# Work moved from VectorE to ScalarE ahead of attention, and 64-row products alternated between the column halves

### Which function is being tuned?

```python
def second_block(...):
    for l in range(2):
        x = x + 0.5 * g1 * swiglu(modulate(rms_norm(x)), w_ff1_in[l], w_ff1_out[l])
        z = modulate(rms_norm(x)) @ w_in[l]
        z_a, z_b, z_c = split_cols(z, ...)
        mixed = concat([rwkv7_mixer(z_a), mla_mixer(z_b), retention_mixer(z_c)]) @ w_out[l]
        x = x + g2 * mixed
        x = x + 0.5 * g3 * swiglu(modulate(rms_norm(x)), w_ff2_in[l], w_ff2_out[l])

# rwkv7_mixer, 4 heads of 64, both directions (the kernel does it in two chunks of 128 tokens)
new = state * w_t - (state . kk_t) (x) kka_t + v_t (x) k_t ;  y_t = new . r_t
# mla_mixer, 8 heads, 64 + 32 query and key channels, 64 value channels
q_pe, k_pe = rotary(q_pe), rotary(kpe)      # k_pe is shared by all heads
p = softmax((q_nope . k_nope + q_pe . k_pe) * scale) ;  o = p @ v
# retention_mixer, 4 heads of 64
scores = (q . k) * exp(log_gamma * distance) ;  y = scores @ v     # distance ahead or behind
```

### Which lines change?

The inverted blocks leave VectorE by one transpose in place of four, and ScalarE copies them into the tiles `z`. ScalarE also takes the copy of the shared key rows and the first half of the decay exponents; the second half and the exponentials move into the rounds of the inversion. The four query swaps get a bank each, two before input pair 10 and two behind it, and each pair of query tiles is finished before the next. The values of two heads are taken in one go, with the products alternating between output rows 0 to 63 and 64 to 127; carrying the state, retention's values and the reads of the chunks alternate the same way.

```diff
+        swap_bank = lambda p: ps[(5, 6, 3, 4)[p]]
...
-            for p in range(4):
-                if p < 2:
-                    pe.wait_ge(k_out, 3 + p)
-                else:
-                    pe.wait_ge(by_sin, p - 1)
-                pe.matmul(ps[5 + p % 2][0:96, 0:2 * T], cst["swap_mla"][0:96, 0:96], b["q"][:, 2 * p:2 * p + 2],
+            def swap_q(p):
+                pe.wait_ge(*((k_out, 3), (k_out, 4), (value_out, 1), (value_out, 2))[p])
+                pe.matmul(swap_bank(p)[0:96, 0:2 * T], cst["swap_mla"][0:96, 0:96], b["q"][:, 2 * p:2 * p + 2],
                           start=True, stop=True).then_inc(q_swapped, 1)
+
+            swap_q(0)
+            swap_q(1)
             in_pair(10)
+            swap_q(2)
+            swap_q(3)
             beside_last(pe)
             in_pair(11)
...
+            sc.wait_ge(kpe_raised, 1)
+            sc.activation(b["k"][HEAD:96], ps[7][HEAD:96, 0:T].unsqueeze(1).broadcast_to([32, 8, T]), ACT.Copy)\
+                .then_inc(kpe_out, 1)
+            sc.wait_ge(substituted, 1)
+            sc.wait_ge(cleared, 3)
+            for q in range(4):
+                part = slice(32 * q, 32 * q + 32)
+                sc.activation(b["z"][part, :, :, part],
+                              flat_blocks[part].rearrange("p (t o g j) -> p o g j t", o=2, g=4, j=4)[:, 0], ACT.Copy)\
+                    .then_inc(z_out, 1)
+            sc.wait_ge(small_here, 32)
+            sc.wait_ge(lg_made, 1)
+            for h in range(4):
+                sc.activation(decay[h], cst["ahead"], ACT.Identity, scale=lg[:, h:h + 1]).then_inc(spread_ahead, 1)
             pair_out(10)
-            for h in range(4):
-                sc.wait_ge(spread, 2 * h + 2)
-                sc.activation(decay[h], decay[h], ACT.Exp).then_inc(decayed, 1)
             beside_last(sc)
             pair_out(11)
...
-            ve.wait_ge(cleared, 3)
-            for q in range(4):
-                part = slice(32 * q, 32 * q + 32)
-                ve.transpose(b["z_twice"][part, part, :, 0:16],
-                             x_blocks[part].rearrange("p s t -> p t s")).then_inc(substituted, 1)
-            ve.wait_ge(lg_made, 1)
-            link(ve.tensor_scalar(lg, lg, -1.0, None, MUL))
-            ve.wait_ge(small_here, 32)
-            for h in range(4):
-                ve.tensor_scalar(decay[h], cst["ahead"], lg[:, h:h + 1], None, MUL).then_inc(spread, 1)
-                ve.wait_ge(spread, 2 * h + 1)
-                ve.scalar_tensor_tensor(decay[h], cst["behind"], lg[:, 4 + h:5 + h], decay[h], MUL, ADD).then_inc(spread, 1)
-            ve.wait_ge(kpe_raised, 1)
-            ve.tensor_copy(b["k"][HEAD:96], ps[7][HEAD:96, 0:T].unsqueeze(1).broadcast_to([32, 8, T]))
+            ve.transpose(flat_blocks, x_blocks.rearrange("p s t -> p t s")).then_inc(substituted, 1)
             wide = lambda x: x.unsqueeze(1).broadcast_to([96, 2, T])
             for p in range(4):
                 tiles = slice(2 * p, 2 * p + 2)
                 ve.wait_ge(q_swapped, p + 1)
-                ve.tensor_tensor(b["turned"][:, tiles], ps[5 + p % 2][0:96].rearrange("p (a b) -> p a b", b=T),
+                ve.tensor_tensor(b["turned"][:, tiles], swap_bank(p)[0:96].rearrange("p (a b) -> p a b", b=T),
                                  wide(tables[0:96, 1, 1]), MUL).then_inc(by_sin, 1)
                 ve.tensor_tensor(b["q"][:, tiles], b["q"][:, tiles], wide(tables[0:96, 1, 0]), MUL).then_inc(by_cos, 1)
-            for p in range(4):
-                tiles = slice(2 * p, 2 * p + 2)
                 ve.wait_ge(by_sin, p + 1)
                 ve.wait_ge(by_cos, p + 1)
                 ve.tensor_tensor(b["q"][:, tiles], b["q"][:, tiles], b["turned"][:, tiles], ADD).then_inc(q_ready, 1)
...
-        probT = ring[:, mark + 12 * T:mark + 16 * T].rearrange("p (a b c) -> p a b c", a=2, b=NT)
+        probT = ring[:, mark + 12 * T:mark + 20 * T].rearrange("p (a b c) -> p a b c", a=4, b=NT)
...
-        score_bank = lambda u: ps[(0, 3, 1, 2)[u % 4]]
+        score_bank = lambda u: ps[(0, 1, 3, 2)[u % 4]]
         turn_bank = lambda u: ps[4 + u % 2]
-        mix_bank = lambda h: ps[6 + h % 2]
+        mix_bank = lambda p: ps[6 + p % 2]
...
-                pe.wait_ge(*((enter.in_out, 10), (enter.value_out, NT), (enter.in_out, 11), (enter.in_out, 12))[u])
+                pe.wait_ge(*((enter.in_out, 10), (enter.in_out, 11), (enter.by_sin, 3), (enter.in_out, 12))[u])
...
-            pe.wait_ge(enter.by_sin, 4)
+            pe.wait_ge(enter.by_sin, 2)
+            pe.wait_ge(enter.kpe_out, 1)
...
-            def values(h):
-                pe.wait_ge(copied, 2 * h + 2)
-                if h >= 2:
-                    pe.wait_ge(stored, h - 1)
+            def values(p):
+                pe.wait_ge(copied, 4 * p + 4)
+                if p >= 2:
+                    pe.wait_ge(stored, p - 1)
                 else:
-                    pe.wait_ge(by_sin, h + 1)
+                    pe.wait_ge(by_sin, p + 1)
                 for j in range(NT):
-                    mm = pe.matmul(mix_bank(h)[head_rows(h), 0:T], b["l_values"][:, j, h * HEAD:(h + 1) * HEAD],
-                                   probT[:, h % 2, j], start=j == 0, stop=j == NT - 1)
-                mm.then_inc(mixed, 1)
+                    for h in (2 * p, 2 * p + 1):
+                        mm = pe.matmul(mix_bank(p)[head_rows(h), 0:T], b["l_values"][:, j, h * HEAD:(h + 1) * HEAD],
+                                       probT[:, h % 4, j], start=j == 0, stop=j == NT - 1)
+                        if j == NT - 1:
+                            mm.then_inc(mixed, 1)
...
-                if u >= 6 and u % 2 == 0:
-                    values((u - 6) // 2)
+                if u >= 8 and u % 4 == 0:
+                    values((u - 8) // 4)
...
-                    pe.wait_ge(enter.substituted, 4)
+                    pe.wait_ge(enter.z_out, 4)
...
-                for half in range(2):
-                    for pair in range(2):
-                        ch = slice(pair * P + half * HEAD, pair * P + half * HEAD + HEAD)
-                        o = ps[3 + d][rows_of(half), pair * HEAD:(pair + 1) * HEAD]
-                        pe.matmul(o, tok[:, 0, d, ch], v_tok[:, n, head(half, pair)], start=True, stop=False)
-                        mm = pe.matmul(o, tok[:, 1, d, ch], neg_p[:, 2 * d + n, 2 * half + pair], start=False, stop=True)
-                mm.then_inc(carried, 1)
+                for pair in range(2):
+                    for m in range(2):
+                        for half in range(2):
+                            ch = slice(pair * P + half * HEAD, pair * P + half * HEAD + HEAD)
+                            o = ps[3 + d][rows_of(half), pair * HEAD:(pair + 1) * HEAD]
+                            seen = (v_tok[:, n, head(half, pair)], neg_p[:, 2 * d + n, 2 * half + pair])[m]
+                            mm = pe.matmul(o, tok[:, m, d, ch], seen, start=m == 0, stop=m == 1)
+                            if pair == m == 1:
+                                mm.then_inc(carried, 1)
...
-            def ret_values_of(h):
-                pe.wait_ge(weighted, h + 1)
+            def ret_values_of(p):
+                pe.wait_ge(weighted, 2 * p + 2)
                 for t in range(NT):
-                    mm = pe.matmul(ps[3 + h // 2][rows_of(h % 2), T:2 * T], ret_values[:, t, h * HEAD:(h + 1) * HEAD],
-                                   score[:, h, t], start=t == 0, stop=t == NT - 1)
-                mm.then_inc(ret_mixed, 1)
+                    for h in (2 * p, 2 * p + 1):
+                        pe.matmul(ps[3 + p][rows_of(h % 2), T:2 * T], ret_values[:, t, h * HEAD:(h + 1) * HEAD],
+                                  score[:, h, t], start=t == 0, stop=t == NT - 1).then_inc(ret_mixed, 1)
 
             def read_chunks(n):
-                for half in range(2):
-                    for pair in range(2):
-                        o = read_bank(n, half)[rows_of(half), pair * P:(pair + 1) * P]
-                        for d in range(2):
-                            g, j = 2 * d + n, 2 * half + pair
-                            pe.matmul(o, v_tok[:, n, head(half, pair)], bkT[:, g, j], start=pair == d == 0, stop=False,
-                                      skip_group_check=True)
-                            pe.matmul(o, neg_p[:, g, j], bbT[:, g, j], start=False, stop=False, skip_group_check=True)
+                for pair in range(2):
+                    for d in range(2):
+                        for half in range(2):
+                            o = read_bank(n, half)[rows_of(half), pair * P:(pair + 1) * P]
+                            pe.matmul(o, v_tok[:, n, head(half, pair)], bkT[:, 2 * d + n, 2 * half + pair],
+                                      start=pair == d == 0, stop=False, skip_group_check=True)
+                        for half in range(2):
+                            o = read_bank(n, half)[rows_of(half), pair * P:(pair + 1) * P]
```

(66 more changed lines are left out.)

### What does the profiler show before the change?

One profiled execution on the slowest core, in us unless ns is written; L12 is line 12 of the kernel. 1 busy time (PEld: TensorE's weight loads), 2 busy tenths in 40 slices (PEclk: granted clock), 3 DMA queues, 4 the chain that ended last, 5 costly groups with the idle time before them and its releaser, 6 DMA issues. The chain is left out here.

```text
span 2769.8 us, 29357 instructions
## 1 busy us (share of the span) xinstructions
PE 2321.4 (84%) x12064; PEld 1598.8 (58%) x12064; DVE 846.0 (31%) x1584; ACT 380.2 (14%) x854; POOL 6.1 (0%) x11
## 2 busy tenths in 40 slices
PE   8997877566556665666899998999999999899998
PEld 5863752111111111111788885888888888588887
DVE  5345641010000010000543267431034415843001
ACT  2123020000000000000200134210010004231000
POOL 0000000000000000000000000000000000000000
PEclk9997989888887788788999999999999999999999
DMA  9710769999999999999986321086458833105430
GB/s 384 297 73 1 278 262 427 427 427 428 428 428 428 428 428 428 428 427 426 390 302 230 129 84 61 1 335 260 150 209 305 292 128 114 42 21 228 152 122 16
DMA packets 74908, 721.63 MB, mean 261 GB/s; under 512 B 8624, under 2 KB 11696, under 8 KB 13232
## 3 DMA queue, kind: packets, MB, share of 16 engines
q1 hardware_dynamic: 74800, 720.09, 64.4%
HBM read 719.01 MB, written 1.05 MB: 260 GB/s over the span
## 5 line engine op out<-in xcount | busy, mean ns | idle before, releaser
L1543 PE MATMUL bank<-pool 128*128 128x256 f32 x2720 | 596.6, 381 | 6.2 <-ACT pool L1470 6.2
L1543 PEld LDWEIGHTS bank<-pool 128*128 128x128 f32 x2720 | 517.8, 191 | 80.9 <-issue 12.3
L1134 PE MATMUL bank<-pool,moe_x_cur 128*32 128x512 f32 x1792 | 266.5, 731 | 137.7 <-DMA pool<-in_w_expert 137.3
L1575 PE MATMUL bank<-trunk_proj,pool 128*128 128x256 f32 x1408 | 306.4, 380 | 0.0
L1575 PEld LDWEIGHTS bank<-trunk_proj,pool 128*128 128x128 f32 x1408 | 267.1, 190 | 36.0 <-issue 0.8
L1134 PEld LDWEIGHTS bank<-pool,moe_x_cur 128*32 128x32 f32 x1792 | 55.0, 122 | 332.4 <-DMA pool<-in_w_expert 224.2
L1150 PE MATMUL bank<-pool,moe_hidT 128*32 128x512 f32 x896 | 150.3, 807 | 82.6 <-DMA pool<-in_w_expert 75.2
L1761 PE MATMUL bank<-pool 128*128 128x256 f32 x672 | 150.1, 384 | 0.0
L1302 DVE TENSOR_TENSOR moe_hid<-bank,moe_silu 128x512 f32<-128x512 f32 x16 | 11.1, 692 | 448.0 <-ACT moe_silu L1258 448.0
L1761 PEld LDWEIGHTS bank<-pool 128*128 128x128 f32 x672 | 129.4, 193 | 21.4 <-issue 3.8
L1150 PEld LDWEIGHTS bank<-pool,moe_hidT 128*32 128x32 f32 x896 | 29.0, 132 | 183.7 <-DMA pool<-in_w_expert 117.0
(11 more groups left out here) (585 smaller groups left out, 2223.1 us busy)
## 6 DMA issues: line engine op xcount, KB each, us to landing
pool<-in_w_expert SPq DMA_DIRECT2D x168, 2048.0 KB, 35.6
pool<-in_w_ff SPq DMA_DIRECT2D x132, 1024.0 KB, 7.0
pool<-in_w_ada SPq DMA_DIRECT2D x66, 1024.0 KB, 7.1
moe_more<-in_w_expert SPq DMA_DIRECT2D x24, 2048.0 KB, 36.0
pool<-in_w_in SPq DMA_DIRECT2D x40, 1024.0 KB, 4.8
pool<-in_w_mod SPq DMA_DIRECT2D x24, 1024.0 KB, 8.0
pool<-in_w_out SPq DMA_DIRECT2D x10, 1024.0 KB, 10.0
pool<-in_small SPq DMA_DIRECT2D x2, 2560.0 KB, 13.2
```

The source lines that it names most:

```text
L1134: mm = pe.matmul(ps[b][quarter[g], :], x_cur[:, u], w[:, b, g], start=u == 0, stop=u == up_panels - 1)
L1543: mm = pe.matmul(self.ps[p % 3][:, j * T:(j + 1) * T], w[:, j * KD + k], self.hT[:, k], start=k == 0, stop=k == KD - 1)
L1575: mm = pe.matmul(self.ps[3 + q % 2][:, 0:T], w, x[:, k], start=k == 0, stop=k == nk - 1)
```

### How fast was the old version?

| what | value |
| --- | --- |
| time, median of three | 2772.48 us (2771.59 to 2773.01) |
| profiled execution | 2771.85 us, span 2769.8 us |
| PE, PEld busy | 2321.4 us (84%), 1598.8 us (58%) |
| DVE, ACT busy | 846.0 us (31%), 380.2 us (14%) |
| PE's wait for DVE at the third query swap, first layer | 11.13 us, until 1686.31 |
| input pair 9, first layer: 32 product records | 7.07 us, from 1655.16 |
| PE's wait at the third query swap, second layer | 11.11 us, until 2397.82 |
| first attention score of the main loop, by layer | 1704.17, 2414.92 |
| DVE: eight passes for the decay exponents, first layer | 1678.41 to 1683.23 |
| DVE: copy of the shared key rows, 32x2048 | 2.29 us |

### What was expected?

The prediction took TensorE's wait for VectorE's queue as the limit where the change acts. Its terms summed to 18.3 us less per layer, 36 us for both, giving 2736 us, range 2723 to 2748 us.

### Did it help?

Change in run time: -1.1%.

| | before | after |
| --- | --- | --- |
| median | 2772.64 us (2771.59 to 2773.01, 4 runs) | 2740.99 us (2737.93 to 2745.46, 4 runs) |
| profiled execution, span | 2771.85, 2769.8 us | 2739.52, 2737.5 us |
| busy PE, DVE, ACT | 2321.4, 846.0, 380.2 us | 2306.7, 823.1, 397.2 us |

The ratio is 0.9888 with a 95% interval of 0.9871 to 0.9905: 31.6 us less, between 26 and 36.

What follows compares the result with a forecast made beforehand.

Steps and rivals of the forecast that it cites:

- four terms: Per layer: 15.5 us less before attention's scores, 2.5 less in final reads, 1.8 less in attention, 1.5 more in inversion's last rounds.
- The main cause: Before the third query swap TensorE waits 11.13 us for VectorE's queue; moving most of that work to idle ScalarE removes it.
- The same stretch, its size: From the second query swap to attention's scores: third score near 1688.3 instead of 1704.17, about 15.5 us less per layer.
- two swaps 0.9: In the new order, the two query swaps behind the input products were taken to need 0.9 us.
- Attention, the step that failed: In attention, values of two heads at once save some 0.4 us per head, counted as 1.8 us per layer.
- nearly as busy: In attention ScalarE was said to be nearly as busy as TensorE, so only 1.8 us per layer was counted.
- fits: Before attention's scores, ScalarE's copies and VectorE's sums were said to fit by their lengths in the new order's time.
- The final reads: In the final reads, alternating products of 64 output rows between column halves saves about 2.5 us per layer.
- The price in the inversion's rounds: In the inversion's last rounds, an extra table load and four exponentials cost 1.5 us per layer.
- The way to a slower kernel: ScalarE's four strided block copies and wide key copy run several times longer, scores come 16 us later; kernel near 2778 us.

### Why was the prediction right, and where it missed?

I forecast 2736 us, 36 us less; measured were 2740.99 us, 31.6 us less. The main cause of the gain is that VectorE's work was moved to ScalarE: with that alone the kernel took 27.2 us less. The direction, this cause and most of the size held; of the four terms one had the wrong sign. A layer is told here in five stretches: up to attention (from VectorE's first transpose of the inverted blocks to the first score of attention's main loop), attention, the rounds of the inversion, the chunk steps of RWKV, and the final reads with the norms.

- **The main cause.** The prediction said that VectorE's queue (four transposes, decay exponents, a key row copy) keeps TensorE waiting 11.1 us for the third query swap, and that moving it to an idle ScalarE frees the path. That is so: with the moved work alone the kernel took 2745.88 us, 27.2 us less, and the stretch up to attention fell from 34.88 to 20.86 us. The transposes themselves fell from 8.88 us to 1.98. Some 3.2 of those 14 us are clock, not wait: before, behind its idle 11 us, TensorE had a granted clock of 0.50 until past 1692, in which the last two query swaps took 3.5 us and input pair 10 took 8.47; without the idle time they take 1.7 and 7.07. The window of the kernel before:

```profile
1688.00:1692.00 4.00, 4.00 (x9) 2.35 (x8) 3.26 (x7) 0.00 (x0) 0.00 (x0) 0.50 0.00 0
```

- **The same stretch, its size.** Forecast 15.5 us per layer, measured 14.5 and 13.7. I followed the new order in the trace of before and had two readings wrong. I took 1674.2 for the end of the second query swap, where only the first one ends; the four records from 1673.30 take 1.72 us, so the second ends at 1675.0. And I took "two swaps 0.9" for the third and fourth, which took 1.72 (1681.68 to 1683.40), four records of 0.43 each. Together that is 1.6 us; the main loop's first score came at 1689.43, only 1.1 us behind my 1688.3, since the stage began 0.2 us earlier and the other steps were a little shorter. (1704.17 less 1688.3 would have been 15.9; I put 15.5.) The second layer gained less because before it lost less to the clock: its input pair 10 took 7.71 us and the stretch 34.10. The new order was also not needed for it: taken alone it saved 16.6 us, but on top of the moved work it shortened the stretch by only 0.5 us (20.88 to 20.37).
- **Attention, the step that failed.** Forecast 1.8 us less per layer; measured 0.4 and 0.7 us more. The reason given, that a pair of heads would hold TensorE for the time of one, was right: with the alternated 64-row products alone attention took 20.36 us in place of 22.41. (That ScalarE is "nearly as busy" was not: it was busy for 15.83 of the 22.41 us, TensorE for 20.80.) What I left out came from the other parts. ScalarE's work "fits", but its table load of 1.28 us for the exponentials no longer ends before it is needed: it waits for VectorE's first maximum of the scores, which the new order puts behind the passes of the last two query swaps. With both the moved work and the new order, and the values taken head by head as before, attention took 23.31 us at full clock against 22.41, 0.9 more. And TensorE's granted clock fell in attention's first units, to 0.53 from 1697.5 to 1701, where it had stayed at 1.00 before. By these figures attention without that fall would take 20.36 + 0.90 = 21.3 us, an estimate, so the fall cost 1.5 us in the first layer and 1.8 in the second (22.80 and 23.11 less 21.3). Kernels in which only one of the two layers had the fall put it near that: 21.76 against 20.37 us with the new order left out, 24.58 against 23.31 with the values by head. The length of the fall alone does not give its price: in the first layer 3.5 us at 0.53 give away 1.6 us, but in the second 6.5 us at about half would give away 3.2, and there TensorE's idle time in attention was 0.9 us shorter.
- **The final reads.** Forecast 2.5 us less per layer, measured 2.6 (29.02 to 26.39 us), 2.6 in the second layer too. With alternation alone it was 2.8 and 2.9, which keeps it apart from everything else.
- **Carrying the state** was not counted; the chunk steps gained 0.5 us in each layer, in every kernel with the alternated products and in no other.
- **The price in the inversion's rounds.** Forecast 1.5 us per layer, measured 0.7 (25.50 to 26.21 us). The table load is there but overlaps waits that ScalarE had before (of 1.13, 0.48 and 0.56 us near the end of the rounds). ScalarE's timeline of the kernel after:

```profile
1732.38 0.60 ACT L3180 ACTIVATE pool<-bank 128x512 f32<-128x512 f32 x1 [0.73 <-PE bank L2923]
1733.00 1.28 ACT L3194 ACT_TABLE_LOAD   x1
1734.29 0.63 ACT L3194 ACTIVATE pool<-pool 128x512 f32<-128x512 f32 x1
1734.95 0.38 ACT L3188 ACTIVATE pool<-bank 64x256 f32<-64x256 f32 x1
```

  The load takes 1.28 us and the next function follows at once, so a switch of tables costs 1.3 us of ScalarE. The Trainium skill, ScalarE: Activation LUTs, What ACT_TABLE_LOAD costs, has 1283 ns for the load, as here, and 2.66 us for the whole switch with a drain; this trace shows no such drain, neither behind the function before (done at 1732.98) nor ahead of the next (from 1734.29), and the measurement decides.
- **The way to a slower kernel** that I named, ScalarE's strided copies running several times longer, did not come: they took 4.47 us together and the key row copy 1.87, half and four fifths of what VectorE needed for its transposes and its copy.
- **The parts together.** What came beyond the moved work is the alternation. With both, and the new order left out, the kernel took 2736.70 us, 9.2 less than with the moved work alone, and the stretches of both layers are 9.2 us shorter too. The new order on top of these brought nothing that the times show: 2740.99 us, and 2738.84 when the same kernel was timed beside the one without it. The forecast of 36 us is about what the kernel without the new order reached, but that is no merit of the forecast, whose terms were added up for another kernel.

What stays open is what makes the clock fall. Windows of the kernel after, first and second layer (stretch, length, busy time of PE, PEld, DVE, ACT, POOL, granted clock, DMA share, GB/s):

```profile
1689.40:1693.00 3.60, 2.75 (x13) 1.53 (x12) 2.99 (x10) 1.96 (x8) 0.00 (x0) 1.00 0.59 196
1693.00:1696.00 3.00, 1.66 (x8) 0.94 (x8) 2.93 (x10) 1.89 (x8) 0.00 (x0) 1.00 1.01 426
1696.00:1697.50 1.50, 0.87 (x5) 0.47 (x4) 1.46 (x6) 0.94 (x6) 0.00 (x0) 1.00 1.02 431
1697.50:1701.00 3.50, 3.12 (x12) 1.81 (x13) 2.02 (x7) 2.07 (x8) 0.00 (x0) 0.53 1.02 431
...
2384.50:2388.00 3.50, 2.74 (x13) 1.52 (x12) 2.90 (x10) 1.86 (x8) 0.00 (x0) 1.00 0.67 187
2388.00:2390.50 2.50, 1.07 (x6) 0.73 (x7) 2.46 (x7) 1.58 (x6) 0.00 (x0) 1.00 1.01 423
2390.50:2393.00 2.50, 2.29 (x8) 1.05 (x6) 2.43 (x8) 1.68 (x6) 0.00 (x0) 0.53 1.00 423
2393.00:2397.00 4.00, 4.00 (x16) 2.47 (x16) 2.02 (x9) 1.74 (x6) 0.00 (x0) 0.50 0.85 356
```

TensorE is sparsely busy at 1.00, and then comes the fall. The kernel with the moved work alone comes as busy into attention and kept the clock in both layers; the one with alternation alone has the same sparse units and kept it too, but behind a slow spell and an 11 us wait. Open is also how much each of the moved pieces brought.

### What carries over to other kernels?

Where one engine waits for another, count everything in the other's queue ahead of the wanted item, and move what nobody needs yet; here that alone brought 27.2 us, and a reordering that attacked the same wait did not add to it. Before adding up terms, ask what each needs at its new place: a table load that used to be hidden, and a clock that had stayed up before, ate the 2 us per layer that alternation brings attention on its own. Products of 64 output rows are worth alternating between the column halves wherever TensorE sets the pace and more than a few of one half follow each other.

### What did the runs show of the hardware?

- At the full clock the two column halves worked side by side: eight 256-column records of 64 output rows in 1.08 us, where four of one half took the same. They did so without strict alternation as well where runs are short: retention's values, head after head with four records each, took 2.01 us for sixteen records before the change and 2.01 us after.
- One transpose over 128 partitions took 1.98 us, four over 32 partitions and as many elements each 8.88 us: VectorE's time followed the elements per partition, not the partitions in use.
- TensorE's granted clock fell from 1.00 to about half (2.4 to 1.2 GHz) in attention without any idle time over 1.1 us ahead of it: in the first layer of the kernel after TensorE had been busy for 5.3 of the 8.1 us before, in the second for 3.8 of 6.0. It came back after some 3.5 to 7 us, with the products going on. The same kernel with the new order left out kept it at 1.00 in one layer and not in the other.
- Behind an idle time of 11 us the granted clock was 0.50, and input pair 10 took 8.47 and 7.71 us in the two layers where it takes 7.07 at 1.00.
